# ACT rounds the later weight tiles in place of POOL, and some waits of TensorE move to other places in the program order

## The diff under test

ACT makes `w_hi` of the tiles 72 to 102 (`weight_high` is added at places in ACT's order), and POOL only `w_lo`. The mean of the squares of the first chunk (`out_means(0)`), which PE ran in the first half of tile `T_F + 2`, comes after the second half, and ACT's root with it. In the first branch DVE drains the two units of the last tile between the last pooled units, not after them all. In the output product's first tile PE runs the rows 0 to 6 of both units first and then the eighth row of both; the context's mean comes half a tile later, and the scaling of the context one tile later on DVE. The steps by which DVE picks the core's own columns (`taken`) are spread differently among the evictions of the keys, and one of ACT's pieces of the gating unit comes before the first two exponentials.

```diff
@@ -877,11 +877,6 @@
                 split(b, b + 1, 16)
             pool.sem_inc(u_d, 1)
 
-            def split_next(t):
-                pool.wait_ge(w_begun, t)
-                split(t % 2, t + 1, 16 * (t // 2) + 16)
-
-
             def low_next(t):
                 pool.wait_ge(w_high, t + 2)
                 nc.gpsimd.tensor_tensor(w_lo[:, t % 2, :], w_raw[:, t % 2, :], w_hi[:, t % 2, :],
@@ -932,14 +927,17 @@
                 nc.gpsimd.tensor_tensor(xl[:, k, 0:W], scaled[:, k % 3, :], xh[:, k, 0:W],
                                         ALU.subtract).then_inc(xl_ready, 1)
 
+            def context_low(n):
+
+                for k in range(KT)[rows_half(n)]:
+                    pool.wait_ge(xh_ready, 3 * KT + k + 1)
+                    nc.gpsimd.tensor_tensor(xl[:, k, T:TA], ctx_raw[:, k, :], xh[:, k, T:TA],
+                                            ALU.subtract).then_inc(xl_ready, 1)
+
             for t in range(T_M + 3, T_SV):
-                split_next(t)
-                if t == T_K2 - 1:
-
-                    for k in range(KT):
-                        pool.wait_ge(xh_ready, 3 * KT + k + 1)
-                        nc.gpsimd.tensor_tensor(xl[:, k, T:TA], ctx_raw[:, k, :], xh[:, k, T:TA],
-                                                ALU.subtract).then_inc(xl_ready, 1)
+                low_next(t)
+                if t in (T_K2 - 1, T_K2):
+                    context_low(t - T_K2 + 1)
                 if t == T_K2 + 1:
                     window_low(0)
                 if T_K2 + 2 <= t <= T_V2:
@@ -1327,9 +1325,11 @@
                         act.dma_start(pair(zal, h), z_d[Z_ZA + 2 * h:Z_ZA + 2 * h + 2].rearrange("t p n -> p t n"))\
                            .then_inc(o_in, 16)
                 weight_high(t + 1)
-                if n and n % 2 == 0 and n <= 2 * NCW:
+                if n > 2 and n % 2 == 0 and n <= 2 * NCW:
                     out_root(n // 2 - 1)
                 evict(t, 1)
+                if n == 2:
+                    out_root(0)
                 if n == 1:
                     for h in range(HEADS):
                         silu_in(h)
@@ -1371,8 +1371,7 @@
                 gate_load(j + 2)
 
             for j in range(8):
-                if j < 2:
-                    weight_high(T_M + 1 + j)
+                weight_high(A_TILES[j] + 1 if j not in (4, 7) else A_TILES[j])
                 if j < 7:
                     gate_sigmoid(j + 1)
                 if j == 3:
@@ -1382,6 +1381,7 @@
                 if j in (4, 7):
                     for u in range(8):
                         pooled_high(8 * (j == 7) + u)
+                    weight_high(A_TILES[j] + 1)
                 gate_next(j)
                 if j in (1, 2):
                     q_high(j - 1)
@@ -1396,6 +1396,7 @@
 
             gate_sigmoid(8)
             for t in range(8):
+                weight_high(T_B + t + 1)
                 if t < 7:
                     gate_sigmoid(t + 9)
                 merged_high(t)
@@ -1436,6 +1437,7 @@
                 act.activation(src, src, ACT.Identity, bias=bias_of).then_inc(xh_ready, 1)
 
             for t in range(KT):
+                weight_high(T_OUT + t + 1)
                 out_squares(t)
                 if t == 0:
                     for c in range(2):
@@ -1467,6 +1469,7 @@
                     act.wait_ge(bank_free[u % 2], u // 2 + 2)
                 act.activation(keys[:, t, 0:W], keys[:, t, 0:W], ACT.Identity, bias=key_bias[:, t:t + 1])
 
+            weight_high(T_K2 + 1)
             keys_kept(0)
             act.wait_ge(o_st, MEAN["window"])
             for n in range(2):
@@ -1474,14 +1477,17 @@
                    .then_inc(std_ready, 1)
             window_high(0)
             window_high(1)
+            weight_high(T_K2 + 2)
             keys_kept(1)
             window_high(2)
             keys_shifted(0)
             window_high(3)
+            weight_high(T_K2 + 3)
             keys_kept(2)
             window_high(4)
             keys_shifted(1)
             window_high(5)
+            weight_high(T_K2 + 4)
             keys_kept(3)
             act.wait_ge(own_made, 1)
             act.activation(own_sq[:, :, :], x2[:, :, :], ACT.Square).then_inc(z_ready, 1)
@@ -1489,8 +1495,11 @@
             keys_shifted(2)
             window_high(7)
             keys_shifted(3)
+            weight_high(T_V2 + 1)
+            weight_high(T_V2 + 2)
             act.wait_ge(o_st, MEAN["own"])
             act.activation(x2_root[:, :], pb[1][:, 0:E], ACT.Sqrt, bias=epsc[:, 0:1]).then_inc(std_ready, 1)
+            weight_high(T_V2 + 3)
             act.wait_ge(own_made, 2)
             for n, c in enumerate(BLOCKS):
                 act.wait_ge(own_done, n + 1)
@@ -1554,6 +1563,7 @@
                                            bias=col[:, m:m + 1])
                     v.then_inc(side_act, 1)
 
+            side(0)
             at_exp(0)
             at_exp(1)
             for s in range(AH + 1):
@@ -1570,7 +1580,7 @@
                     side(s)
                 if s + 2 <= AH:
                     at_exp(s + 2)
-                if s != 5:
+                if s not in (0, 5):
                     side(s)
             act.wait_ge(at_ot, 5)
             for i in range(4):
@@ -2082,12 +2092,20 @@
                         dve.wait_ge(u_out[n], 64)
                 for n in range(2):
                     a_unit(j, n)
+                    if j == 7:
+                        pooled(14 + n)
+                        pooled_low(12 + n)
                 if j in (1, 2):
                     q_low(j - 1)
                 if j in (4, 5):
                     q_low(j - 2)
                 if j == 6:
-                    pooled_all(8)
+                    for u in range(8, 14):
+                        pooled(u)
+                        if u > 9:
+                            pooled_low(u - 2)
+            pooled_low(14)
+            pooled_low(15)
 
             for t in range(8):
                 b = t % 2
@@ -2177,9 +2195,10 @@
                 if t == 4:
                     dve.wait_ge(std_ready, ROOT["context"])
                     nc.vector.reciprocal(ctx_root[:, :], ctx_root[:, :]).then_inc(rstd_ready, 1)
+                if t == 5:
                     dve.wait_ge(rstd_ready, RECIPROCAL["context"])
                     context_scaled(0)
-                if t == 5:
+                if t == 6:
                     context_scaled(1)
 
             def window_reciprocal(n, half):
@@ -2231,22 +2250,26 @@
             window_scaled(1)
             keys_window(0, 1)
             window_scaled(2)
-            chain(taken(x2, mix, E, 1, range(0, 3)))
+            chain(taken(x2, mix, E, 1, range(0, 2)))
             keys_window(1, 0)
             window_scaled(3)
+            chain(taken(x2, mix, E, 1, range(2, 3)))
             keys_window(1, 1)
-            taken(x2, mix, E, 1, range(3, len(PLACES))).then_inc(own_made, 1)
+            chain(taken(x2, mix, E, 1, range(3, 5)))
             window_scaled(4)
             keys_window(2, 0)
+            taken(x2, mix, E, 1, range(5, len(PLACES))).then_inc(own_made, 1)
             window_scaled(5)
             keys_window(2, 1)
             dve.wait_ge(z_used, KT - 1)
-            chain(taken(own, mix, REGION, CH, range(0, 2)))
+            chain(taken(own, mix, REGION, CH, range(0, 1)))
             window_scaled(6)
+            chain(taken(own, mix, REGION, CH, range(1, 2)))
             keys_window(3, 0)
+            chain(taken(own, mix, REGION, CH, range(2, 3)))
+            keys_window(3, 1)
             window_scaled(7)
-            keys_window(3, 1)
-            chain(taken(own, mix, REGION, CH, range(2, len(PLACES))))
+            chain(taken(own, mix, REGION, CH, range(3, len(PLACES))))
             chain(taken(own_root, z_root[:, :].unsqueeze(1), REGION, CH, range(len(PLACES))))
             chain(nc.vector.tensor_scalar(own_mask[:, :, :], own_root[:, :, :], 0.0, None, ALU.is_gt))
             for k in range(KT):
@@ -2705,7 +2728,7 @@
                 pe_tile_unit(pe, t, 0)
                 if t == T_F:
                     out_partial(NCW - 1)
-                if t > T_F and not odd and c <= NCW:
+                if t > T_F + 2 and not odd and c <= NCW:
                     out_means(c - 1)
                 if odd and c < NCW:
                     out_fore(c)
@@ -2717,6 +2740,8 @@
                             pe.wait_ge(s_f, LIGHT + c)
                             outer_products(fkt[(c - 1) % 2], fv[(c - 1) % 2] if c > 1 else vbuf[:, 0, :], 2, fu_mm)
                 pe_tile_unit(pe, t, 1)
+                if t == T_F + 2:
+                    out_means(0)
             def pooled_products(t, first):
 
                 pe.wait_ge(w_split, t + 1)
@@ -2749,11 +2774,27 @@
                     pe_tile_unit(pe, A_TILES[j], n, ah, al)
             for t in range(8):
                 pe_tile(pe, T_B + t, xhi=bh, xlo=bl, ready=(((q_yl,), 1, 2), ((q_yl,), 2, 2)) if t == 0 else ())
-            for t in range(KT):
```

(25 more changed lines are left out.)

## The computation

```python
# first block: two branches, merged, projected, added to x
o_n = rmsnorm(o, gla_norm_g).reshape(B, L, GLA_VW)
yA = (o_n * silu(zA)) @ w_branch_a
yB = (multiscale_pool(uB, w_pool, pool_scale) * silu(zB)) @ w_branch_b
merged = sigmoid(gA) * yA + sigmoid(gB) * yB
x = x + gate_x * (merged @ w_out)
x = rmsnorm(x, final_norm_g)
# second block: keys and values of x and of a context of 256 tokens
h = rmsnorm(x, norm1_g) * (1 + scale) + shift
hc = rmsnorm(ctx, norm1_g) * (1 + scale_c) + shift_c
z = h @ w_in
kc, vc = split(hc @ w_in[:, ATT_W:3 * ATT_W])
```

## Where the time went without the edit

| | us |
|---|---|
| time, median of 3 runs (lowest, highest) | 1254.18 (1251.07, 1255.12) |
| profiled execution, its own time | 1262.17 |
| span of its slowest core (core 3) | 1260.4 |
| spans of the 8 cores | 1232.4 to 1260.4 |
| granted TensorE clock of the cores | 0.950 to 0.976 |
| PE busy, of the span | 1164.2 (92%) |
| DVE busy | 768.3 (61%) |
| ACT busy | 445.0 (35%) |
| POOL busy | 418.9 (33%) |

### Its profile

One profiled execution on the slowest core, in us unless ns is written; L12 is line 12 of the kernel. 1 busy time (PEld: TensorE's weight loads), 2 busy tenths in 40 slices (PEclk: granted clock), 3 DMA queues, 4 the chain that ended last, 5 costly groups with the idle time before them and its releaser, 6 DMA issues.

```text
span 1260.4 us, 18780 instructions; the slowest of 8 cores (1232.4 to 1260.4 us)
## 1 busy us (share of the span) xinstructions
PE 1164.2 (92%) x7532; PEld 1075.9 (85%) x7532; DVE 768.3 (61%) x1209; ACT 445.0 (35%) x733; POOL 418.9 (33%) x217
## 2 busy tenths in 40 slices
PE   5898999999998999999989998999889798879997
PEld 1477897889997999999879998998878587679997
DVE  1676998603658776785257646676789945533321
ACT  2354211246565366443243334222243124531101
POOL 0234312212220233323749235665459810000000
PEclk9999888889999899999999999999999899899999
DMA  8964969743344435533834383354211169047880
GB/s 279 327 208 129 306 216 317 256 143 110 121 128 105 124 116 141 141 99 116 292 132 149 127 292 95 104 172 130 68 50 34 50 207 325 2 138 268 297 297 21
DMA packets 78838, 208.97 MB, mean 166 GB/s; under 512 B 7840, under 2 KB 30432, under 8 KB 73504
## 3 DMA queue, kind: packets, MB, share of 16 engines
q1 hardware_dynamic: 57888, 159.24, 40.1%
q10 hardware_dynamic: 20864, 48.54, 11.4%
HBM read 182.97 MB, written 24.77 MB: 165 GB/s over the span
## 4 chain that ended last, share of the span: by engine, by line
PE 69%; DVE 8%; DMA 7%; POOL 7%; ACT 5%; issue 3%; ACTq 0%; SPq 0%; DVEq 0%; POOLq 0%
PE pb L484 34%; PE g L2844 8%; PE g L2508 5%; DMA w_raw<-in_wall 3%; PE pb L3012 3%; PE g L2568 2%; PE g L2614 2%; PE g L2812 2%; POOL w_lo L887 2%; DMA ga<-z_d 2%; DMA mod_raw<-in_modt 2%; PE g L2462 2%; POOL w_lo L871 2%; POOL xl L932 1%; POOL w_hi L868 1%
## 5 line engine op out<-in xcount | busy, mean ns | idle before, releaser
L484 PE MATMUL pb<-xh,w_hi 128*128 128x320 f32 (+4 forms) x1144 | 378.3, 331 | 32.4 <-DVE mix L2136 6.0
L484 PE MATMUL pb<-xh,w_lo 128*128 128x320 f32 (+4 forms) x1144 | 367.0, 321 | 0.0
L887 POOL TENSOR_TENSOR w_lo<-w_raw,w_hi 128x1024 fp32r<-128x1024 f32 x54 | 157.6, 2918 | 400.5 <-ACT w_hi L1043 400.5
L484 PE MATMUL pb<-xl,w_hi 128*128 128x320 f32 (+6 forms) x888 | 285.5, 322 | 0.0
L484 PEld LDWEIGHTS pb<-xh,w_hi 128*128 128x128 f32 x1144 | 223.4, 195 | 41.6 <-issue 20.1
L484 PEld LDWEIGHTS pb<-xh,w_lo 128*128 128x128 f32 x1144 | 223.7, 196 | 3.5 <-issue 1.7
L484 PEld LDWEIGHTS pb<-xl,w_hi 128*128 128x128 f32 x888 | 173.1, 195 | 1.6
L868 POOL TENSOR_TENSOR w_hi<-w_raw,one 128x1024 fp32r<-128x1024 f32 x33 | 69.8, 2115 | 146.9 <-DMA w_raw<-in_wall 75.5
L1043 ACT ACTIVATE w_hi<-w_raw 128x1024 fp32r<-128x1024 f32 x70 | 73.8, 1054 | 83.8 <-PE g L2508 32.8
L1612 DVE CUSTOM_DVE_ANT_0 prod<-mod_later,crow_sb 128x1024 f32<-128x1024 f32 x56 | 86.0, 1536 | 13.4 <-DMA mod_later<-in_modw 6.2
L981 ACT ACTIVATE stage<-pb 128x320 f32<-128x320 f32 x88 | 38.2, 434 | 158.7 <-PE pb L484 158.2
(11 more groups left out here) (391 smaller groups left out, 2218.8 us busy)
## 6 DMA issues: line engine op xcount, KB each, us to landing
r_raw<-in_ring SPq DMA_DIRECT2D x80, 512.0 KB, 5.1
w_raw<-in_wall SPq DMA_DIRECT2D x77, 512.0 KB, 4.0
mod_later<-in_modw SPq DMA_DIRECT2D x28, 1024.0 KB, 10.7
w_raw<-in_wall ACTq DMA_DIRECT2D x28, 512.0 KB, 5.5
z_d<-stage ACTq DMA_DIRECT2D x40, 320.0 KB, 2.7
mod_raw<-in_modt SPq DMA_DIRECT2D x8, 1024.0 KB, 15.0
ga<-z_d ACTq DMA_DIRECT2D x16, 320.0 KB, 3.1
xin<-in_xT SPq DMA_DIRECT2D x2, 2048.0 KB, 18.9
```

Of the source, the lines that this page charges most:

```text
L484: mm = pe.matmul(pb[bank][:, 0:n], w[:, b, wc:wc + P], x[:, k, tokens], start=(count == 0), stop=(count == total - 1))
L887: nc.gpsimd.tensor_tensor(w_lo[:, t % 2, :], w_raw[:, t % 2, :], w_hi[:, t % 2, :], ALU.subtract).then_inc(w_split, 1)
```

## Forecast, written ahead of the run

PE was taken to set the end, its idle time between tiles being what can be won. Waits for POOL, evictions and the mean gave 16.3 us, the clock 3 us: 19 us less, 1235 us, range 1222 to 1250.

## On the chip

The kernel now needs 1.1% less time.

The changed kernel took 1250.2 us in the median of 4 runs (1238.18 to 1294.69) beside 1254.65 (1251.07 to 1259.34) of the kernel before; the ratio is 0.9886 with an interval of 0.9837 to 0.9935, which is 14.3 us less on 1254.65 us. In these too two neighbouring cores can show a granted clock near 0.95 over the whole span where the others have 0.97, and are some 20 us longer.

The account below looks back on a forecast made before the run.

Parts of the forecast that it names:

- The sum of 19 us: Whole kernel: 16.3 us of PE's waits won back plus 3 us from the granted clock, giving 1235 us.
- The waits for the low part should go: Weight tiles: POOL's waits of 6.1 and 3.2 us vanish, 9.3 us less about 2 that DVE's chain takes back.
- ACT had room: Value stage: ACT, busy 3.98 of 45 us, can take the roundings at 1.05 us each.
- The way to the other side: Output and key stages: ACT's roundings come late, 1 us more at each of a dozen tiles, 1264 us; slower 0.07.
- DVE does the same work in another order: DVE's evictions: the work is only reordered, so about half of their waits counts, 5 of 10.5 us.
- The mean of the first chunk: Stretch 600 to 640 us: PE was idle 6.4 us, of which 4 us would be won.
- The clock: Two stretches with idle gaps, clock 0.91 and 0.92: full clock would save about 6 us, half counted, 3 us.

## Looking back

### Why the prediction came near, and where it was wrong

**The main cause.** The kernel became faster because POOL no longer rounds the weight tiles 72 to 102. That part alone, in the kernel before, shortened the stretch from the first chunk's mean to the last norm from 620.6 to 603.8 us (medians of eight cores); all other parts without it gave 615.9, and the whole change 612.4. It works in two ways. POOL's own queue is shorter, so the waits of 6.1 and 3.2 us for its low parts went. And DVE is no longer held: an instruction of DVE on 128x320 that began inside a subtraction of POOL took 2.70 us and ended 0.34 us after it, and 0.55 us in the changed kernel, where POOL's subtraction began after it. DVE's busy time over the whole span fell from 768.3 to 717.0 us. That this goes with the rounding and not with the other parts is shown by the branches and the output product, 720 to 922 us (window, PE, PEld, DVE, ACT, POOL, clock, DMA share, GB/s), with nearly the same number of DVE instructions, in the kernel before, with all parts but the rounding, in the changed kernel and with the rounding alone:

```profile
720.00:922.00 202.00, 184.47 (x1189) 181.87 (x1189) 136.24 (x147) 60.83 (x100) 117.57 (x56) 0.95 0.36 110
720.00:922.00 202.00, 183.37 (x1182) 181.10 (x1181) 138.31 (x144) 59.77 (x99) 120.41 (x57) 0.95 0.35 114
720.00:922.00 202.00, 179.07 (x1152) 175.31 (x1151) 84.70 (x142) 82.43 (x122) 67.53 (x33) 0.96 0.36 112
720.00:922.00 202.00, 186.16 (x1223) 182.66 (x1222) 90.88 (x151) 86.59 (x129) 66.56 (x33) 0.97 0.37 119
```

Over all eight cores DVE was busy for 132 to 144 us with POOL rounding and for 85 to 100 without. With that, DVE's evictions were in time, in the orders that it had. This relief of DVE has no term in the forecast. How the 16.8 us divide between the two ways is not shown.

**The forecast and its sum.** 1235 us was forecast, 19 us less, with a range of 1222 to 1250. Measured was 0.9886 of the time before (0.9837 to 0.9935), 14.3 us less. The direction holds, and the size is near. But a part of the 14.3 us is probably not of the change. Of 16 executions of the kernel before whose cores are listed 13 had cores at a granted clock near 0.95 or lower, the three kept ones of the changed kernel had none, and over the stretch from the first mean to the last norm the medians of the cores differ by 8.2 us. The sum of 19 us was thus more than twice what the change gave by that measure. That the forecast came near is in part luck: the low parts' waits cost 20.9 us on the slowest core where their going was to give 9.3, the relief of DVE that paid for it wasn't foreseen, and the slow pairs probably made the measured gain larger.

**"The waits for the low part should go" is the step that failed.** The forecast took 1 us off each rounding (2.1 us on POOL, 1.05 on ACT) and asked only whether ACT had room, not where each rounding stands in ACT's order. The two old waits went, 9.3 us, and ten new ones came, 20.9 us on the slowest core. Three of them are 14.5 us, and the trace names what stood before each on ACT: a gate's load and four SiLU pieces (4.1 us), the last pooled unit (5.0), and the wait for the load of x (5.4). In ACT's timeline of the changed kernel at the start of the second branch (start, us, operation, idle before it):

```profile
776.93 0.47 ACT L1361 ACTIVATE bh<-yb 128x320 fp32r<-128x320 f32 x1 [3.95 <-DVE yb L2071]
780.45 0.47 ACT L1361 ACTIVATE bh<-yb 128x320 fp32r<-128x320 f32 x1 [3.05 <-DVE yb L2071]
...
780.83 1.04 ACT L1041 ACTIVATE w_hi<-w_raw 128x1024 fp32r<-128x1024 f32 x1
```

the rounding could not begin before the last two pooled units, for which ACT had waited 3.95 and 3.05 us. With the roundings put ahead of such waits the changed kernel's waits for low parts fell from 20.9 to 11.0 us, and the stage from the last pooled product to the window's mean from 148.1 to 134.8 us.

**The way to the other side that the forecast named was half right.** It said that ACT's roundings come late behind operands that wait for DVE, with 1 us at each of a dozen tiles and nothing regained. The mechanism was there, ten tiles and 2.1 us each. That nothing is regained was wrong: with the rounding alone there were nine such waits, 14.0 us, and the kernel was still 16.8 us shorter from the first mean to the last norm.

**"DVE does the same work in another order" was wrong twice.** The forecast counted half of the evictions' waits, 5 us, as the gain of the new orders. All of these waits went. But with POOL rounding again and the new orders kept, PE waited 10.3 us for evictions in the output product, more than the 5.3 before, and with the rounding alone and the old orders only 1.2; what frees DVE is POOL. And beside ACT's rounding the new orders cost time. Draining the first branch's last tile between the pooled units delays the last pooled unit, and so ACT's rounding for the second branch: PE waited 5.0 us for it, and 0.2 with the orders as before. A step that picks the core's own columns was put ahead of the keys' last eviction, on DVE of the changed kernel:

```profile
958.63 0.48 DVE L2223 SCALAR_TENSOR_TENSOR keys<-pb,z_root 128x320 f32<-128x320 f32 x1
959.03 4.10 DVE L2242 SCALAR_TENSOR_TENSOR own<-mix,col,own 128x3072 f32<-128x3072 f32 x1
963.16 0.49 DVE L2223 SCALAR_TENSOR_TENSOR keys<-pb,z_root 128x320 f32<-128x320 f32 x1
```

and PE's wait ahead of the values is 5.9 us; its value products begin at 963.86. With both orders as before, that wait was 1.8 us, and the whole stretch 601.6 us instead of 612.4, though the attention part took 55.2 us instead of 52.4. With the context's scaling and mean back too it was 597.2.

**The mean of the first chunk was sized well.** 4 us were forecast; the wait fell from 4.4 to 0.9 us, and the time from the first mean to the last from 79.3 to 75.5 us, and to 75.1 in the kernel that has the moves without the rounding. What was left out of the sum is the attention part: it went from 55.8 to 52.4 us, also with the moves without the rounding. One of the moves puts a piece of the gating unit earlier there, but the 3.4 us can't be given to it alone: with that piece still early and the two orders of DVE put back, this part took 55.2 us, and 53.4 with the context's steps put back too. Without the piece, in the kernel with the rounding alone, it took 56.5.

**The clock.** 3 us were counted for the granted clock, half of what full clock in two stretches would give. In the first of them, from 600 to 640 us, it came: 0.91 or 0.96 on the cores of the kernel before and 0.91 to 0.96 with the rounding alone, 1.00 on all eight cores of the changed kernel and of the one with the moves alone, in which PE's wait at the mean is short. Its gain is inside the 3.8 us of that stage. In the second it hardly came. The forecast read 0.92 from 983 to 1028 us on a core that was late by some 20 us; on a core in time the same window had 1.00 before and after, and the value stage itself went from 0.92 to 0.94. At the output product's end the changed kernel had 0.89 where the rounding alone had 1.00. How much of the result this is can't be separated from the waits.

**Left open.** The eighth row put last in the first output tile wasn't tried by itself; nor were the roundings ahead of ACT's waits and the old orders of DVE tried together, though each left 11.0 or 13.6 us of waits for low parts. And the two orders were put back together: that the first accounts for the 7.0 us in the stage to the window's mean and the second for the 6.0 us in the stage to the values is read from where each acts, and not from a run of each.

### What to carry to other kernels

When work moves to an engine that has room, look at the place in that engine's order and not only at its busy time: an operation of 1 us behind a wait for another engine costs what the wait costs, here 4.1 to 5.4 us at three tiles. When an engine that shares a path with another is relieved, read the other's durations anew before its order is tuned, since orders made for the old waits can make new ones: here the parts together gave 8.2 us, and one of them alone 16.8. Where the slowest of many cores is the metric, compare also the median of the cores, stage by stage.

### What the runs showed of the hardware that was not expected

- DVE instructions with two inputs in SBUF were held while POOL's subtraction ran, to its end: 2.70 us for what took 0.54 us by itself, in the output product before the change. The median of eight such instructions was 2.68 us there, 2.67 with all parts but the rounding, and 0.55 in the changed kernel. The held time is inside the instruction's own duration, and the profile shows it as busy time.
- The granted clock was low on two neighbouring cores of the eight for one stretch, and not always the same one: 0.82 between 150 and 300 us on core 3 in one execution of the kernel before (0.99 on core 0), 0.83 between 1090 and 1240 us on core 0 in another (0.96 on core 2), and in that one 0.82 between 600 and 700 us on cores 6 and 7. It cost these cores some 15 to 26 us, more than the change gave.
- Equal idle time did not mean an equal clock. On the two lines below, of the changed kernel and of the one with the rounding alone, PE is busy for 27.2 and 27.6 of 32 us, but the granted clock was 0.89 and 1.00, and in the second it ran 187 matmuls against 165. The second kernel is some 7 us further on in the program here:

```profile
890.00:922.00 32.00, 27.20 (x165) 26.01 (x164) 19.26 (x28) 17.40 (x34) 17.38 (x12) 0.89 0.15 50
```

```profile
890.00:922.00 32.00, 27.58 (x187) 26.50 (x186) 20.10 (x31) 17.26 (x34) 14.01 (x12) 1.00 0.22 67
```
